# Delta rule: root of beta folded into K and V, Q kept as convolved, 16x16 inverses on VectorE by way of a DMA relayout, attention half of the output projection ahead of the scan

## The chip, the cores and the metric

The kernel runs on one core of a Trainium2 chip. The metric is the device time of one execution in microseconds. The engines spoken of here are TensorE (PE: products and transpositions), VectorE (DVE), ScalarE (ACT), GpSimd (POOL) and the queue of SyncE (SP), from which most transfers are issued. All tensors are float32. In the trace one float32 product shows as two records of TensorE, one transposition as one record.

## The reference, cut to what matters

A block of 512 tokens, width 1024: RMSNorm, one input projection, sliding-window attention beside a gated delta rule, one output projection, then a mixture of 32 experts with 4 per token. The change touches the delta rule (4 heads of 128, chunks) and the output projection:

```python
u = rms_norm(h);  aq,ak,av,dq,dk,dv,dz,db,da = split(u @ w_in)
q,k,v = split(silu(causal_conv4(concat(dq,dk,dv))))      # per channel
q = l2_norm(q) * 128**-0.5;  k = l2_norm(k)              # per head
beta = sigmoid(db);  g = cumsum(-exp(a_log) * softplus(da + dt_bias))
decay = exp(g_i - g_j) for j <= i, else 0
lower = strict_tril((k*beta) @ k.T * decay)
u, w  = solve(I + lower, [v*beta, k*beta*exp(g)])        # triangular
intra = (q @ k.T) * decay
scan: v_new = u - w @ S;  o = (q*exp(g)) @ S + intra @ v_new
      S = S*exp(g_last) + (k*exp(g_last-g)).T @ v_new
o = rms_norm(o) * silu(dz)
h = h + concat(attention, o) @ w_out                     # then the experts
```

The kernel works with chunks of 128 tokens in the delta rule (four chunks c = 0..3, four heads each).

## The kernel before

One function writes out each engine's program; semaphores join them. The stages with their times in the profile:

- 0 to 88 us: norm of the input and the token-major part of the projection, in slabs of weight columns (`SLABS`, L30) that SP loads: attention q, k, v into AQ, and z, beta, a into DZ.
- 88 to 200 us: the channel-major part. Twelve `conv_unit`s, one for each 128 channels of dq (0 to 3), dk (4 to 7) and dv (8 to 11), each of 8 products 128x512. They run in a loop of turns `for i in range(CHU + 2)` that PE, ACT and DVE each have in their own program (PE before L693, ACT L471, DVE L1112). In turn i PE computes conv_unit(i), the attention products and transpositions of the chunk of that turn, and transposes the tile of turn i-2 back to token-major order (L750, four transpositions into the bank XP). DVE runs the four taps of the convolution (L1060, L1064), softmax pieces and silu. ACT runs the sigmoid (L486), the exponentials of attention (L491, L492), the copy of the transposed probabilities PT (L499), the copy of XP into QTM, KTM or VTM (L505), the copy of the attention output into CAT (L509) and the squares for the norms of q and k (L455, ACT `square`, spread over turns 6 to 10 by `NORM_AT`). After its use of every second conv tile PE passes a small identity transposition (`slab_used`) that tells SP a weight buffer is free; there are 11 of them in the program.
- 200 to 258.6 us: `prepare(c)` for each chunk: the cumulative decay along a row (grow), transpositions of KH, KB, QN and QE (L673) with ACT copies, the products KHT·KBT and KHT·QNT (`li`), exponentials of the differences on ACT (L466), the decayed triangles LT and INT on DVE (L1105, L1108). The first two chunks are prepared in turns 12 and 13. From 236 us on the 128x128 triangle is inverted by doubling, `LEVELS = [2, 4, 8, 16, 32, 64]`, with four steps (one for each chunk) at each level. One step is: product p1 on PE, copy on ACT (L525 to L529), product p2 on PE, update on DVE (L1157 to L1173); POOL makes the masked triangle CT of the next level (L337).
- 258.6 to 276.2 us: in this profile the levels 16, 32 and 64 (12 steps).
- 276.2 to 308.7 us: `uw(c)` and the scan over the four chunks. The attention half of the output projection of the first 128 tokens (8 products 128x512, `early_outproj`) is put between the scan's products, 2, 1, 1, 1 and 3 at a time.
- 308.7 to 365.4 us: the rest of the output projection, eight units (t, half): 4 products for t = 0, 8 products for t = 1, 2, 3; between them transpositions for the norm, router logits and top 4.
- 365.4 to 393.3 us: the lists of tokens for each expert. 393.3 to 1403.6 us: the experts, 81 blocks of 32 rows, weights streamed by the SP queue.

## Time and profile before

| | us |
|---|---|
| runs | 1400.71, 1407.35, 1401.35 (median 1401.35) |
| profiled execution | 1405.41, of which the span of the trace is 1403.6 |
| busy share of the span | PE 88%, DVE 36%, POOL 22%, ACT 15% |
| chain that ended last | PE 42%, DMA 42%, DVE 6%, issue 5% |
| mean granted TensorE clock | 0.944 |

Most of the span is the experts' stage, where the transfer engines are nearly always busy. A row of a timeline gives the start in us from the span's start, the length, the engine, the line, and in brackets the idle time of the engine just before it and what it waited for. "W" is any part of the two large buffers. "PEclk" is the granted TensorE clock, 1.00 for 2.4 GHz and 0.50 for 1.2 GHz.

### The profile page before, as it was taken

To read this page: it belongs to the slowest core of one execution; us is meant where nothing else is said; L and a number is where in the kernel's file an instruction comes from. 1 tells how busy PE (TensorE), PEld (TensorE's weight loads), DVE (VectorE), ACT (ScalarE), POOL (GpSimd) and SP (SyncE) were. 2 spreads that over 40 slices of the span, in tenths; PEclk is the share of its full clock that TensorE was granted. 3 is DMA by queue.
4 is the path that set the end of the run, shared out by engine and by line. 5 is a ranking of instruction groups with operands and counts; after the bars stand their busy time and mean duration, and the time that the engine had idled before them with its cause. 6 is when DMAs were issued, how large, how long until landed. Compare 5 with 4: busy or idle time off the path is not lost.

```text
span 1403.6 us, 30963 instructions
## 1 busy us (share of the span) xinstructions
PE 1233.0 (88%) x12241; PEld 593.2 (42%) x12242; DVE 507.3 (36%) x1200; ACT 215.8 (15%) x436; POOL 309.8 (22%) x412
## 2 busy tenths in 40 slices
PE   7989988999879988797889799997988677799887
PEld 6864548975533333232324233432433222243333
DVE  1236865642523333233233333332333322243332
ACT  3135545232100000000000000000000000000000
POOL 3000016300022222222222222332222222132222
PEclk9999999899779999998989999999999988899999
DMA  5221010239688999999999999999999999999991
GB/s 187 67 73 60 31 60 1 61 116 383 247 343 332 418 418 418 418 416 416 419 416 416 417 371 392 411 410 418 418 418 416 417 421 422 420 418 360 418 419 33
DMA packets 63059, 446.06 MB, mean 318 GB/s; under 512 B 12625, under 2 KB 33049, under 8 KB 38449
## 3 DMA queue, kind: packets, MB, share of 16 engines
q1 hardware_dynamic: 46272, 424.58, 73.2%
q0 software_dynamic: 15600, 16.81, 5.6%
q10 hardware_dynamic: 1152, 4.19, 0.7%
q8 instruction: 24, 0.39, 0.1%
q14 instruction: 11, 0.08, 0.0%
HBM read 435.11 MB, written 14.81 MB: 321 GB/s over the span
## 4 chain that ended last, share of the span: by engine, by line
PE 42%; DMA 42%; DVE 6%; issue 5%; ACT 2%; POOL 1%; SPq 1%; POOLq 1%; DVEq 1%; ACTq 0%
DMA BDN<-in_expert_b_down 20%; PE PS L601 18%; DMA XG<-hn_scratch,IDXC 17%; PE PS L945 14%; PE PS L958 5%; DMA out<-Y,IDXS 3%; PE PSC L601 3%; DVE XT L1281 2%; DVE GU L1290 1%; POOL IDXC L368 1%; DMA W<-in_w_in 1%; SPq L199 1%; PE PS L750 0%; DVEq L1327 0%; DVE BDN L1306 0%
## 5 line engine op out<-in xcount | busy, mean ns | idle before, releaser
L945 PE MATMUL PS<-W,XT 128*32 128x512 f32 x5184 | 601.0, 617 | 125.7 <-DVE XT L1281 115.3
L945 PEld LDWEIGHTS PS<-W,XT 128*32 128x32 f32 x5184 | 168.4, 113 | 518.5 <-issue 399.0
L958 PE MATMUL PS<-W,AT 128*32 128x256 f32 x5184 | 294.6, 379 | 1.2 <-DVE AT L1301 1.2
L601 PE MATMUL PS<-W 128*128 128x512 f32 (+7 forms) x994 | 267.9, 429 | 3.0 <-issue 0.7
L958 PEld LDWEIGHTS PS<-W,AT 128*32 128x32 f32 x5184 | 169.5, 110 | 145.7 <-issue 47.8
L601 PEld LDWEIGHTS PS<-W 128*128 128x128 f32 (+2 forms) x994 | 166.4, 199 | 85.2 <-issue 73.7
L1290 DVE TENSOR_TENSOR GU<-PS,BGU 128x512 f32<-128x512 f32 x81 | 56.0, 692 | 353.7 <-PE PS L945 350.1
L386 POOL DMA_INDIRECT out<-Y,IDXS x81 | 130.1, 1606 | 102.7 <-ACT Y L590 95.9
L590 ACT ACTIVATE Y<-SIG,ident 128x256 f32<-128x256 f32 x81 | 41.3, 510 | 619.4 <-DMA out<-Y,IDXS 599.1
L371 POOL DMA_INDIRECT XG<-hn_scratch,IDXC x82 | 88.0, 1074 | 73.8 <-POOL IDXC L368 67.8
L382 POOL COPY IDXS<-IDX 128x1 uint32 (+1 forms) x81 | 14.9, 185 | 361.8 <-DMA out<-Y,IDXS 361.5
L1281 DVE STREAM_TRANSPOSE XT<-XG 128x256 f32<-128x256 f32 x82 | 52.9, 646 | 83.3 <-DMA XG<-hn_scratch,IDXC 83.2
L584 ACT ACTIVATE SIG<-GU 128x256 f32<-128x256 f32 x81 | 33.8, 418 | 313.2 <-DVE GU L1292 307.7
L368 POOL COPY IDXC<-IDX 128x1 uint32 (+1 forms) x82 | 29.8, 364 | 232.7 <-DVE XT L1281 215.7
L1305 DVE LOAD_MASK_SELECT BGU<-BGU x32 | 0.4, 14 | 203.4 <-DMA BDN<-in_expert_b_down 201.3
L1301 DVE STREAM_TRANSPOSE AT<-GU 128x256 f32<-128x256 f32 x81 | 52.9, 653 | 34.9 <-PE PS L958 32.3
L601 PE MATMUL PSC<-W 128*128 128x64 f32 (+5 forms) x376 | 48.6, 294 | 7.4 <-DVE W L1259 5.0
L601 PEld LDWEIGHTS PSC<-W 128*128 128x128 f32 (+2 forms) x376 | 45.2, 210 | 14.2 <-DVE W L1263 5.1
L331 POOL TENSOR_TENSOR W<-W,SM 128x512 f32<-128x512 f32 x4 | 5.5, 1382 | 194.3 <-DVE W L1097 194.3
L1298 DVE SCALAR_TENSOR_TENSOR GU<-GU,SIG 128x256 f32<-128x256 f32 x81 | 34.4, 425 | 2.8
L1296 DVE TENSOR_TENSOR SIG<-SIG,GU 128x256 f32<-128x256 f32 x81 | 33.9, 419 | 0.0
L1310 DVE TENSOR_TENSOR SIG<-PS,BDN 128x256 f32<-128x256 f32 x81 | 31.0, 382 | 3.8 <-PE PS L958 3.8
(243 smaller groups left out, 594.1 us busy)
## 6 DMA issues: line engine op xcount, KB each, us to landing
W<-in_expert_w_gate_up SPq DMA_DIRECT2D x128, 2048.0 KB
W<-in_expert_w_down SPq DMA_DIRECT2D x64, 2048.0 KB
W<-in_w_in SPq DMA_DIRECT2D x9, 1024.0 KB, 6.3
W<-in_x SPq DMA_DIRECT2D x8, 512.0 KB, 5.0
W<-in_w_in SPq DMA_DIRECT2D x2, 1040.0 KB, 5.4
W<-in_w_out SPq DMA_DIRECT2D x1, 2048.0 KB, 7.6
W<-in_w_out SPq DMA_DIRECT2D x2, 1024.0 KB, 9.9
out<-W ACTq DMA_DIRECT2D x4, 512.0 KB, 9.8
```

What stands on the lines that cost most here:

```text
L368: g.tensor_copy(IDXC[:, 0:1], IDX[:, bass.ds(at, 1)]).then_inc(S_("idx_cur"), 1)
L371: g.indirect_dma_start(out=XG[:, :], out_offset=None, in_=hn_d, in_offset=bass.IndirectOffsetOnAxis(ap=IDXC[:, 0:1], axis=0), bounds_check ...
L386: g.indirect_dma_start(out=acc_d, out_offset=bass.IndirectOffsetOnAxis(ap=IDXS[:, :], axis=0), in_=Y[:, :], in_offset=None, compute_op=ALU ...
L590: a.activation(Y[:, :], SIG[:, :], ACT.Copy, scale=GATEB[:, bass.ds(at, 1)]).then_inc(S_("ys_ready"), 1)
L601: return pe.matmul(o, l, r, start=st, stop=sp_)
L945: last = pe.matmul(GPS[32 * j:32 * j + 32, :].rearrange("p (g n) -> p g n", g=2), XT[:, 32 * k:32 * k + 32], rhs, start=(k == 0), stop=(k ...
L958: last = pe.matmul(DPS[32 * j:32 * j + 32, :], AT[:, 32 * k:32 * k + 32], DNW[p][:, k, j * QW:(j + 1) * QW], start=(k == 0), stop=(k == KD ...
L1281: v.transpose(XTV, XGV).then_inc(S_("xt_ready"), 1)
L1290: tt(GU[:, :], GPS, BGU[p][:, :], ALU.add).then_inc(S_("gu_evac"), 1)
L1296: tt(SIG[:, :], SIG[:, :], GU[:, 0:QW], ALU.mult).then_inc(S_("glu"), 1)
L1298: stt(out=GU[:, 0:QW], in0=GU[:, QW:2 * QW], scalar=1.0, in1=SIG[:, :], op0=ALU.add, op1=ALU.mult).then_inc(S_("act_ready"), 1)
L1301: v.transpose(ATV, ACTV).then_inc(S_("at_ready"), 1)
```

## The change

- `SLABS` brings the K channels before the Q channels; beta and a have their own columns (BA). `TILE_OF` maps turns to channel tiles: turns 0 to 3 are K, 4 to 7 Q, 8 to 11 V.
- The matrix k·beta·kᵀ becomes symmetric: the root of beta is multiplied into K (KA, with the L2 norm, `keys`) and into V (VA, four scaled ACT copies for each turn from 10 on). One transposed copy (KAT) serves both sides.
- Q stays channel-major (QT), unnormalised; silu writes it there. The sum of its squares is made by ACT `square_q` and PE products of one column against ONES (`qss_ps`), in turns 6 to 9 where there were transpositions; the scale is applied to the scan's output.
- `prepare(c)` starts at turn `PREP = 10`. For each chunk there are one set of transpositions and two sets of products.
- `LEVELS = [16, 32, 64]`. The inverses of the 128 diagonal 16x16 blocks (8 blocks, 4 chunks, 4 heads) come from DVE: eight DMAs put the blocks in DRAM so that each partition can read one block, one DMA loads them, fifteen elimination steps of two linked DVE operations each invert all, one DMA stores and eight DMAs bring them back into T.
- The attention half of the output projection, for all tokens, is computed as eight `att_unit`s of 4 products and added to the residual: five ahead of the levels, three inside them (after steps 3, 7 and 11). `early_outproj` is gone, and each unit of the output projection has 4 products.
- The 11 identity transpositions are gone (SP waits for `proj_ps`). The first expert's weights are asked for after the scan's last output.

The core of the diff:

```diff
-SLABS = [(0, 256), (256, 256), (512, 256), (2304, 260), (2564, 260)] + [(768 + 256 * i, 256) for i in range(6)]
-SLABW = 260
+SLABS = [(0, 256), (256, 256), (512, 256), (2304, 256), (2560, 264)] + [(768 + 256 * i, 256) for i in (2, 3, 0, 1, 4, 5)]
+SLABW = 264
+TILE_OF = [4, 5, 6, 7, 0, 1, 2, 3, 8, 9, 10, 11]
...
-LEVELS = [2, 4, 8, 16, 32, 64]
+LEVELS = [16, 32, 64]
...
-                    sp.wait_ge(S_("slab_used"), n - NSL + 1)
+                    m = n - NSL
+                    sp.wait_ge(S_("proj_ps"), NT * (m + 1) if m < 5 else TOKU + 2 * (m - 4))
...
-            wo_v = w_out[512:1024, :].rearrange("(k p) n -> p k n", p=P)
-            sp.dma_start(WO1, wo_v).then_inc(S_("wo_in"), 16)
-            sp.wait_ge(S_("qn_ready"), NT)
-            sp.wait_ge(S_("vb_ready"), NT)
             for kv in range(KV):
                 sp.dma_start(WO0[kv * 64:kv * 64 + 64, :, :],
                              w_out[kv * 256:kv * 256 + 256, :].rearrange("(h d) n -> d h n", h=HP)).then_inc(S_("wo_in"), 16)
-            sp.wait_ge(S_("kv_ps"), 2)
-            sp.wait_ge(S_("o_ps"), 2)
-            for t in range(NT - 1):
+            for t in range(NT):
                 sp.dma_start(H[t], x[t * P:(t + 1) * P, :]).then_inc(S_("res_in"), 16)
-            sp.wait_ge(S_("dn_out"), 2)
+            sp.wait_ge(S_("li"), 2 * NT - 1)
+            for i in range(8):
+                at = slice(16 * i, 16 * i + 16)
+                sp.dma_start(sys_d[at, :].rearrange("s (r j) -> r s j", r=16),
+                             LTS[at, :, :, at].rearrange("r c h j -> r (c h) j")).then_inc(S_("sys_moved"), 16)
+            sp.wait_ge(S_("sys_moved"), 16 * 8)
+            sp.dma_start(SYS, sys_d).then_inc(S_("sys_moved"), 16)
+            sp.wait_ge(S_("sys_done"), 1)
+            sp.dma_start(inv_d, SYT).then_inc(S_("sys_moved"), 16)
+            sp.wait_ge(S_("t_zero"), NT)
+            sp.wait_ge(S_("sys_moved"), 16 * 10)
+            for i in range(8):
+                at = slice(16 * i, 16 * i + 16)
+                sp.dma_start(TS[at, :, :, at].rearrange("r c h j -> r (c h) j"),
+                             inv_d[at, :].rearrange("s (r j) -> r s j", r=16)).then_inc(S_("sys_moved"), 16)
+            sp.wait_ge(S_("li"), 2 * NT)
+            sp.wait_ge(S_("qet"), NT)
+            sp.dma_start(WO1, w_out[512:1024, :].rearrange("(k p) n -> p k n", p=P)).then_inc(S_("wo_in"), 16)
             sp.dma_start(FW, rep(norm_ffn_w)).then_inc(S_("res_in"), 16)
             sp.dma_start(RW, router_w.rearrange("(k p) n -> p k n", p=P)).then_inc(S_("res_in"), 16)
             sp.dma_start(RB, rep(router_b)).then_inc(S_("res_in"), 16)
             sp.dma_start(FWT, norm_ffn_w.rearrange("(k p) -> p k", p=P), allow_slow_non_contiguous=True).then_inc(S_("res_in"), 16)
+            sp.wait_ge(S_("att_proj"), 2 * NT)
+            dn_part(0, 0, [0])
+            sp.wait_ge(S_("bias_zeros"), 4)
+            biases(0, 0)
+            sp.wait_ge(S_("o_ps"), NT)
...
-                g.tensor_tensor(h4(B[c]["CT"]), h4(B[c]["LT"]), bm(MSK[lv + 1], HD), ALU.mult).then_inc(S_("ct"), 1)
+                g.wait_ge(S_("li"), 2 * c + 2)
+                g.tensor_tensor(h4(B[c]["CT"]), h4(B[c]["LT"]), bm(MSK, HD), ALU.mult).then_inc(S_("ct"), 1)
...
+                g.tensor_tensor(h4(B[c]["KBEG"]), h4(B[c]["KA"]), bc(EG[:, 4 * c:4 * c + 4], P), ALU.mult).then_inc(S_("k_scaled"), 1)
+            for c in range(NT - 1):
+                g.tensor_tensor(h4(B[c]["KTE"]), h4(B[c]["KA"]), bc(EGD[:, 4 * c:4 * c + 4], P), ALU.mult).then_inc(S_("k_scaled"), 1)
...
+                if 6 <= i < 10:
+                    square_q(i - 6)
+                if 10 <= i:
+                    hd = i - 10
+                    a.wait_ge(S_("st_ps"), 5 + hd)
+                    for t in range(NT):
+                        ins = a.activation(B[t]["VA"][:, hd * P:(hd + 1) * P], XP[:, t * P:(t + 1) * P], ACT.Copy, scale=SB[:, 4 * t + hd:4 * t + hd + 1])
+                    ins.then_inc(S_("tm_evac"), 1)
...
+                if i in (6, 7):
+                    square_k(2 * i - 12)
+                    square_k(2 * i - 11)
+                if i == 8:
+                    a.wait_ge(S_("meansq"), NT + 2)
+                    a.activation(SB, BETA, ACT.Sqrt)
+                    a.activation(RSK, SSK, ACT.Sqrt).then_inc(S_("sqrt"), 1)
+                    a.wait_ge(S_("sqrt"), NT + 2)
+                if i >= PREP:
+                    prepare(i - PREP)
...
             def prepare(c):
                 if c:
                     pe.wait_ge(S_("dsub"), c)
+                    pe.wait_ge(S_("eg_row"), c)
...
                 if c:
-                    li(c - 1)
-                dt(c, 3, "QE", "qe_ready", c + 1)
+                    products(c - 1)
+            def products(c):
+                pe.wait_ge(S_("dt_ready"), c + 1)
+                if c:
+                    pe.wait_ge(S_("li"), 2 * c)
+                headwise(PS[2], "li_ps", B[c]["KAT"], B[c]["KAT"])
+                for h in range(HD):
+                    hs = slice(h * P, (h + 1) * P)
+                    last = mm(PS[3][:, hs], B[c]["KAT"][:, hs], QT[:, h, c * P:(c + 1) * P], True, True)
...
-                if 2 <= i:
+                if 6 <= i < 10:
+                    hd = i - 6
+                    pe.wait_ge(S_("sqq"), hd + 1)
+                    if hd == 0:
+                        pe.wait_ge(S_("tm_evac"), 4)
+                    for t in range(NT):
+                        last = mm(XP[:, 4 * t + hd:4 * t + hd + 1], SQQ[hd % 2][:, t * P:(t + 1) * P], ONES[:, 0:1], True, True)
+                    last.then_inc(S_("qss_ps"), 1)
+                elif 2 <= i:
                     u = i - 2
                     pe.wait_ge(S_("silu"), u + 1)
-                    if u:
+                    if u == 0:
+                        pe.wait_ge(S_("cw_evac"), 1)
+                    elif u < 4:
                         pe.wait_ge(S_("tm_evac"), u)
+                    elif u == 8:
+                        pe.wait_ge(S_("q_scale"), 1)
                     else:
-                        pe.wait_ge(S_("cw_evac"), 1)
+                        pe.wait_ge(S_("tm_evac"), u - 4)
                     for t in range(NT):
                         last = pe.transpose(XP[:, t * P:(t + 1) * P], ST[u % 2][:, t * P:(t + 1) * P], ident[:, :])
                     last.then_inc(S_("st_ps"), 1)
...
+                if i >= PREP:
+                    prepare(i - PREP)
+            products(NT - 1)
+            def att_unit(n):
+                t, half = n // 2, n % 2
+                if n == 0:
+                    pe.wait_ge(S_("wo_in"), 16 * 2)
+                    pe.wait_ge(S_("conv"), 4 * CHU)
+                if n >= 2:
+                    pe.wait_ge(S_("h_att"), n - 1)
+                for k in range(4):
+                    last = mm(PS[half], CAT[:, k, t * P:(t + 1) * P], WO0[:, k, half * 512:half * 512 + 512], k == 0, k == 3)
+                last.then_inc(S_("att_proj"), 1)
+            for n in range(5):
+                att_unit(n)
+            pe.wait_ge(S_("dt_ready"), NT)
             pe.wait_ge(S_("dsub"), NT)
+            pe.wait_ge(S_("eg_row"), NT)
+            pe.wait_ge(S_("tm_evac"), 8)
+            pe.wait_ge(S_("sys_moved"), 16 * 18)
...
+                if m in (3, 7, 11):
+                    att_unit(5 + m // 4)
...
-            def early_outproj(count):
-                for _ in range(count):
-                    half, k = early.pop(0)
-                    mm(PS[half], CAT[:, k, 0:P], WO0[:, k, half * 512:half * 512 + 512], k == 0, False)
...
-                    last = mm(PS[n % 2], CAT[:, k, t * P:(t + 1) * P], w[:, half * 512:half * 512 + 512], k == 0, k == KD - 1)
+                for k in range(4, KD):
+                    last = mm(PS[n % 2], CAT[:, k, t * P:(t + 1) * P], WO1[:, k - 4, half * 512:half * 512 + 512], k == 4, k == KD - 1)
...
+            def keys(c):
+                tt(h4(B[c]["KA"]), KTM[:, c, :, :], bc(RSK[:, 4 * c:4 * c + 4], P), ALU.mult).then_inc(S_("ka_ready"), 1)
...
+            def att_add(n):
+                t, half = n // 2, n % 2
+                if half == 0:
+                    v.wait_ge(S_("res_in"), 16 * NT)
+                v.wait_ge(S_("att_proj"), n + 1)
+                hh = H[t][:, half * 512:half * 512 + 512]
+                tt(hh, hh, PS[half], ALU.add).then_inc(S_("h_att"), 1)
...
+                if i > PREP:
+                    decayed(i - PREP - 1)
+                if i >= PREP:
+                    differences(i - PREP)
+            decayed(NT - 1)
+            att_add(0)
+            v.wait_ge(S_("sys_moved"), 16 * 9)
+            v.wait_ge(S_("t_zero"), NT + 2)
+            LOW = SYS.rearrange("s (r j) -> s r j", r=16)
+            INV = SYT.rearrange("s (r j) -> s r j", r=16)
+            for k in range(15):
+                n, w = 15 - k, k + 1
+                part = SYP[:, 0:n * w].rearrange("s (r j) -> s r j", r=n)
+                link(tt(part, bc(LOW[:, k, k + 1:16], w), bm(INV[:, k, 0:w], n), ALU.mult))
+                ins = tt(INV[:, k + 1:16, 0:w], INV[:, k + 1:16, 0:w], part, ALU.subtract)
+                if k < 14:
+                    link(ins)
+                else:
+                    ins.then_inc(S_("sys_done"), 1)
+                if k == 7:
+                    att_add(1)
+            att_add(2)
+            att_add(3)
+            v.wait_ge(S_("sys_moved"), 16 * 18)
+            for b in B:
+                v.transpose(b["U"], b["T"]).then_inc(S_("u_init"), 1)
+            att_add(4)
             for m in range(len(LEVELS) * NT):
```

TensorE in turn 6. L601 and L623 are the product helper `mm`; PS and PSC are PSUM banks. Before:

```order
L601 MATMUL PS<-W 128x512 [waits conv,slab_in2]
L601 MATMUL PS<-W 128x512 x7
L601 MATMUL PS<-W 64x256 [waits att_out,pt_ready]
L601 MATMUL PS<-W 64x256
L601 MATMUL PSC<-W 128x128 [waits shifted]
L601 MATMUL PSC<-W 128x128 x3
L740 MATMUL PS<-ident,W 128x128 [waits pt_ready,pnorm]
L740 MATMUL PS<-ident,W 128x128 x3
L750 MATMUL PS<-ident,W 128x128 [waits tm_evac,silu]
L750 MATMUL PS<-ident,W 128x128 x3
```

The same place on TensorE now:

```order
L623 MATMUL PS<-W 128x512 [waits conv,slab_in2]
L623 MATMUL PS<-W 128x512 x7
L623 MATMUL PS<-W 64x256 [waits att_out,pt_ready]
L623 MATMUL PS<-W 64x256
L623 MATMUL PSC<-W 128x128 [waits shifted]
L623 MATMUL PSC<-W 128x128 x3
L758 MATMUL PS<-ident,W 128x128 [waits pt_ready,pnorm]
L758 MATMUL PS<-ident,W 128x128 x3
L623 MATMUL PS<-W 128x1 [waits tm_evac,sqq]
L623 MATMUL PS<-W 128x1 x3
```

The last two rows are other work with another wait: four one-column products that wait for the squares of Q (`sqq`) stand where four transpositions waited for silu and for the evacuation of the turn before.

ScalarE in the same turn, with the sigmoid of the turn first (L486, now L503). Before:

```order
L486 ACTIVATE W<-W 128x512 [waits conv]
L491 ACT_TABLE_LOAD
L491 ACTIVATE W<-W 128x512 [waits shifted]
L492 ACTIVATE SM<-SM 128x4
L499 ACTIVATE W<-PS 128x512 [waits pv_ps,pt_ps]
L505 ACTIVATE W<-PS 128x4x128 [waits st_ps]
L509 ACTIVATE W<-PS 128x4x64 [waits pv_ps]
L455 ACTIVATE W<-W 128x512 [waits z_done,tm_evac]
```

ScalarE in turn 6 now:

```order
L503 ACTIVATE W<-W 128x512 [waits conv]
L508 ACT_TABLE_LOAD
L508 ACTIVATE W<-W 128x512 [waits shifted]
L509 ACTIVATE SM<-SM 128x4
L516 ACTIVATE W<-PS 128x512 [waits pv_ps,pt_ps]
L480 ACTIVATE W<-W 128x512 [waits silu]
L531 ACTIVATE W<-PS 128x4x64 [waits pv_ps]
L475 ACTIVATE W<-W 128x512 [waits z_done,tm_evac] x2
```

The square of Q (L480) stands in the place of the copy of XP (L505), behind the sigmoid, the exponentials and the copy of PT of the same turn.

TensorE between the products of the last chunk and the first step of the levels. Before:

```order
L601 MATMUL PS<-W 128x128 [waits li,dt_ready]
L601 MATMUL PS<-W 128x128 x7
L766 MATMUL PS<-ident,W 128x128 [waits u_init]
L766 MATMUL PS<-ident,W 128x128 x3
L766 MATMUL PS<-ident,W 128x128 [waits u_init]
L766 MATMUL PS<-ident,W 128x128 x3
L601 MATMUL PSC<-W 128x64 [waits t_ready,ct,dsub,dt_ready]
L601 MATMUL PSC<-W 128x64 x3
```

The same place now, behind the products of the last chunk:

```order
L623 MATMUL PS<-W 128x512 [waits conv,wo_in]
L623 MATMUL PS<-W 128x512 x7
L623 MATMUL PS<-W 128x512 [waits h_att]
L623 MATMUL PS<-W 128x512 x3
L623 MATMUL PS<-W 128x512 [waits h_att]
L623 MATMUL PS<-W 128x512 x3
L623 MATMUL PS<-W 128x512 [waits h_att]
L623 MATMUL PS<-W 128x512 x3
L623 MATMUL PSC<-W 128x64 [waits tm_evac,sys_moved,eg_row,ct,dsub,dt_ready]
L623 MATMUL PSC<-W 128x64 x3
```

Five units of the attention half stand there now, and the first product of the levels waits for `sys_moved`, the relayout. Before, this product opened level 2; now it opens level 16.

## Rows read from the trace of the kernel before

**Rows 1.** Windows: stretch, length; busy PE PEld DVE ACT POOL; PEclk, DMA share, GB/s.
```profile
200.42:258.60 58.18, 47.03 (x374) 44.61 (x373) 36.78 (x56) 30.41 (x72) 37.93 (x32) 0.91 0.16 34
258.60:276.19 17.59, 16.63 (x265) 15.91 (x264) 12.78 (x31) 4.17 (x12) 0.53 (x1) 0.85 0.05 12
276.19:308.75 32.56, 30.90 (x190) 25.49 (x189) 13.58 (x27) 11.80 (x22) 0.00 (x0) 0.87 0.22 68
308.75:365.40 56.65, 56.65 (x190) 29.57 (x190) 16.10 (x43) 9.03 (x19) 1.40 (x9) 1.00 0.72 289
393.30:1403.60 1010.30, 875.45 (x10368) 337.88 (x10368) 317.69 (x809) 75.12 (x162) 255.94 (x324) 0.95 0.97 395
```

**Rows 2.** Timeline of PE, turns 6 to 9: start, length, operation, count.
```profile
159.75 0.60 PE L750 MATMUL PS<-ident,W 128*128 128x128 f32 x4
160.19 7.03 PE L601 MATMUL PS<-W 128*128 128x512 f32 x16
167.06 0.27 PE L698 MATMUL PS<-ident 128*128 128x128 f32 x1
...
168.99 0.60 PE L750 MATMUL PS<-ident,W 128*128 128x128 f32 x4
...
177.46 0.60 PE L750 MATMUL PS<-ident,W 128*128 128x128 f32 x4
...
185.55 0.66 PE L750 MATMUL PS<-ident,W 128*128 128x128 f32 x4
```

**Rows 3.** Timeline of ACT in the same turns.
```profile
161.91 1.28 ACT L491 ACT_TABLE_LOAD   x1
163.21 0.63 ACT L491 ACTIVATE W<-W 128x512 f32<-128x512 f32 x1
...
164.32 0.59 ACT L505 ACTIVATE W<-PS 128x512 f32<-128x512 f32 x1
...
165.06 0.64 ACT L455 ACTIVATE W<-W 128x512 f32<-128x512 f32 x1
...
173.45 0.59 ACT L505 ACTIVATE W<-PS 128x512 f32<-128x512 f32 x1
...
180.64 0.59 ACT L505 ACTIVATE W<-PS 128x512 f32<-128x512 f32 x1
...
188.65 0.58 ACT L505 ACTIVATE W<-PS 128x512 f32<-128x512 f32 x1
```

**Rows 4.** Timeline of PE, two pauses: idle time and its cause in brackets.
```profile
98.64 0.63 PE L656 MATMUL PS<-ident,W 128*128 128x128 f32 x4 [2.98 <-ACT W L447]
...
204.82 0.63 PE L750 MATMUL PS<-ident,W 128*128 128x128 f32 x4 [3.89 <-ACT W L505]
```

**Rows 5.** Windows behind these pauses, columns as in Rows 1.
```profile
100.40:107.00 6.60, 6.60 (x15) 3.29 (x16) 5.08 (x13) 3.51 (x5) 0.00 (x0) 0.50 0.00 0
206.00:216.10 10.10, 8.05 (x39) 7.37 (x38) 4.95 (x6) 8.10 (x21) 6.66 (x6) 0.50 0.00 0
```

**Rows 6.** Timeline of DVE: small operations, each linked to the one before.
```profile
377.36 0.17 DVE L1253 CAST W<-W 128x16 int32<-128x16 f32 x1
377.57 0.17 DVE L1254 TENSOR_SCALAR W<-W 128x16 int32<-128x16 int32 x1
```

**Rows 7.** DMA issues of the page: KB each, median us to landing.
```profile
W<-W SPq DMA_DIRECT2D x6, 32.0 KB, 1.9
...
SM<-in_norm_ffn_w SPq DMA_DIRECT2D x1, 4.0 KB, 3.7
```

**Rows 8.** Timeline of SP, one DMA issue.
```profile
60.50 0.60 SPq L240 DMA_DIRECT2D W<-W  x1
```

**Rows 9.** Timeline of PE: the first level-16 step, products of 128 columns.
```profile
230.99 1.95 PE L601 MATMUL PS<-W 128*128 128x128 f32 x16
...
258.51 1.06 PE L601 MATMUL PSC<-W 128*128 128x64 f32 x8
...
276.19 3.78 PE L601 MATMUL PS<-W 128*128 128x128 f32 x16
```

397 lines of the change are left out of this document (172 added, 225 removed).

## The prediction

> **What bounds the kernel now.** I read the windows by stage first [rows 1]. Experts: 1010.3 us at a DMA share of 0.97, so transfers bound it; the change leaves that stage alone, and I let its start shift it one for one. Everything ahead of it has a DMA share far below 1, and TensorE is busy for 47.0 of 58.2 us behind the last projection product, for 16.6 of 17.6 in the last three levels, for 30.9 of 32.6 in the scan and for all 56.65 in the output projection. There the sum is made on TensorE: a product taken out counts in full, and so does a wait. Next come the timelines of TensorE and ScalarE in turns 6 to 9 [rows 2, 3], where waits of TensorE change, and then two pauses with what the granted clock did after them [rows 4, 5]. The change moves about as much on TensorE's path forward as it takes off, so small waits decide.
>
> Prices: eight products 128x512 run from 160.19 to the next start at 167.06, 6.87 us, so 0.86 each [rows 2]; a unit of four costs 3.44. "TensorE paused" below means that its next row starts later than before.
>
> **The change part by part.** All sums go against the profiled execution: 1405.41 us, a span of 1403.6 and 1.8 around it.
>
> *A, the one-column products.* In turns 6 to 9 TensorE had transpositions whose inputs were ready. Now it waits for `square_q` of the same turn, and that stands on ScalarE behind the sigmoid, the exponentials and the PT copy of that turn, where the copy of XP stood. In turn 6 the attention transpositions end at 159.75, and L505 starts at 164.32 [rows 2, 3]. The square takes that place: 164.32 + 0.64 (L455, [rows 3]) = 164.96, a wait of 5.2. Turn 7: 173.45 + 0.64 − 168.99 = 5.1. Turn 8: 180.64 + 0.64 − 177.46 = 3.8. Turn 9: 188.65 + 0.64 − 185.55 = 3.7, plus a table load of 1.30 (161.91 to 163.21, [rows 3]), because the roots of K stand in turn 8 and the sigmoid's table is then fetched only once the convolution of turn 9 is done: 5.0. The lag is counted from the turn's own convolution, so it doesn't shrink when a turn starts later. Sum **+19.1**. Behind the waiting products stands the next conv_unit, and DVE's taps wait for it: nothing hides this.
>
> The Trainium skill ("ScalarE: Activation LUTs", "What ACT_TABLE_LOAD costs") has 1283 ns for the load and some 1380 ns more to drain, 2.66 us for a switch. The trace agrees with the load (1.28) but has the next instruction 1.30 after its start; by the page turn 9 would wait 1.4 longer and the sum would be 1.4 higher.
>
> *B, their own price.* No one-column product is in the trace. Above: eight products of 128 columns take 1.95, four 0.98. Below: nothing. The nearest rows say that width hardly matters: four products of 64 columns are 1.06 with the overlap of their last [rows 9]. I take 0.86. They replace four transpositions of 0.44 (159.75 to 160.19, [rows 2]): **+1.7** for four turns (−1.8 to +2.2).
>
> *C.* Eleven identity transpositions go, each a row of 0.27 that the next row overlaps; 0.11 apiece, **−1.2**.
>
> *D, the clock behind a pause.* After a pause of 2.98 us at 95.66 the granted clock was 0.50 (1.2 GHz) from 100.40 to 107.00; after one of 3.89 it was 0.50 from 206.0 to 216.1 [rows 4, 5]. TensorE was busy for all 6.60 us of the first, so 3.3 were lost; in the second 8.05 busy, 4.0 lost. The new pauses are 3.8 to 5.2 long. Four by 3.3 is 13.2; I take **+11**, as turns 8 and 9 already have fewer attention products. Ends: 0 (the clock stays up) and +16 (four by 4.0).
>
> *E, end of the projection to the first level-16 step.* Before, 58.2: from 200.4 to 258.5 [rows 1, 9]. Now two of four chunks are prepared within the turns, with a third of the transpositions and ACT copies. After the last product come taps, sigmoid and silu (about 4.5), then three rounds of ScalarE work, in each four V copies, one exponential row, four exponentials, one copy: two of 0.58 and eight of a quarter tile, for which I take 0.29 (estimate, half of 0.58), and four hand-overs, 5.4. LT(3) at about +20.9. Then the relayout, all in series: eight issues at 0.64 apiece (0.60 and a gap, [rows 8]) 5.1 and 2.1 to land [rows 7]; one load 2.0; 30 linked operations of DVE at 0.24, a little over the 0.21 from start to start of small ones [rows 6], 7.2, and 0.7 for one addition between them; one store 2.2; eight DMAs back 5.1 and 1.9, the first transposition 0.7: 27.0. Start of the levels at +47.9: **−10.3**. The five att_units (17.2 busy) lie beside the relayout and cost nothing here; TensorE then stops for some 5 us. If a leg takes 3.7 to land, as FWT did [rows 7], four legs are 6.5 later; if the small legs overlap their issues fully, 4 less. Range −14 to −4.
>
> The nearest rows to such legs are the two landings just used; I go by 1.9 for 32 KB, since FWT is cut into single elements, and by the other the sum is 6.5 higher. Here the Trainium skill speaks against the change: "DMA: Bandwidth & Descriptors" ("Specifications") wants pieces of 512 bytes or more for full rate, and the blocks move in runs of 64 bytes. By that rule the legs lie nearer to the slow end, so the sum would be up to 6.5 higher; no row here has so many short runs.
>
> *F, the levels 16 to 64.* Before 17.6 [rows 1]. Now three att_units stand inside: 3 × 3.44 = 10.3. They cover waits of TensorE (17.6 − 16.6 = 1.0 and a bit in the hand-overs): −1.4. The clock was 0.85 on average in that stretch and should stay up for longer between dense units: −1.5. The first steps run at half clock behind the 5 us pause: +3, by D. **+10.4**. If the clock stays low for longer, another +7.
>
> *G, the scan.* Before 32.56 [rows 1]. Eight products leave: of their 6.9 not all was on the path, as some filled waits. Removing the ones at the head and tail gives 1.9 + 0.3 + 1.4 = 3.6. uw(0) and uw(1) ran at half clock before: eight products 3.78 where 1.95 is full speed [rows 9], so 3.5 for both come back if the clock is up by then, which the units between the levels make likely. **−7.1**, −3.6 if it is low.
>
> *H, the output projection.* Busy 56.65 of 56.65, clock 1.00 [rows 1]. Six units lose four products: 6 × 3.44 = **−20.7**. VectorE is busy for 16 us and ScalarE for 9 in that stretch, so no engine is late next, and the transfers to scratch are waited for in no product.
>
> *Rest.* The lists and the experts are the same: 0. POOL's work gets less and lies beside the relayout. On SP the weights of the first experts are still asked for at the scan's end. Before, the transfers of the output projection took 0.72 of 56.65 = 41 us [rows 1]; now a 2 MB part of about 5 us goes ahead, and 36 us stand against an output projection of 56.65 − 20.7 = 36. That just fits. Each microsecond by which it doesn't is one more before the experts, 0 to 3.
>
> Sum: 19.1 + 1.7 − 1.2 + 11 − 10.3 + 10.4 − 7.1 − 20.7 = **+2.9**. From the median of the runs, 1401.35, that is 1404.3; I say 1404.5. The profiled execution itself lay 4 us above the median.
>
> **The rivals.** What this kernel's measurement can tell from no change is about 0.5%, 7 us.
>
> 1. *Forecast: what A and D cost is about what H, E and G give.* 1390 to 1411 with its own terms. Chance 0.42 for a time within 7 us of before; the rest of its spread goes into the shares of 2 and 3.
> 2. *Slower: the pause before the levels leaves TensorE at half clock through level 16 and the units.* Place: the wait for `sys_moved`. A level-16 step is eight products of 64 columns, each four 1.06 [rows 9]; at half clock four steps cost up to 7 more, of which F has 3: +4. The att_unit behind them doubles, +3.4; the other levels +2; the scan doesn't get its 3.5 back: 1404.5 + 13 = about 1417. For it: the second pause above gave ten microseconds at 0.50, and 276.19 is at half clock after levels that kept TensorE 95% busy [rows 1, 5, 9]. Against it: the att_units are dense. It decides once the relayout is later than the fifth unit by more than some 4 us. Relayout legs at 3.7 make it sooner and add to it. Chance 0.36.
> 3. *Faster: the clock isn't taken away by pauses with dense products between them.* D falls away (−11) and F's 1.5: 1392; with legs that overlap, 1388. For it: between the pauses TensorE runs 9 us without a gap. Against it: both rows of [rows 5] follow such stretches. Chance 0.17.
> 4. *The squares arrive in time.* Were ScalarE able to run `square_q` before the sigmoid's wait, A and D would vanish: about 1374. The order of ScalarE's instructions forbids it, as the wait of the sigmoid on `conv` stands ahead. 0.05.
>
> **How the numbers follow.** Faster by over 0.5%: cases 3 and 4, 0.22. Within: 0.42. Slower: 0.36. The time is that of the likeliest. The range reaches to the other cases: below to 1390, which leaves out case 4 and the lower half of case 3; above to 1419, which takes in case 2 and leaves out only slow legs together with a low clock.
>
> **What would show it.** On TensorE in turns 6 to 9, pauses of about 5, 5, 4 and 5 us released by ScalarE's square, and a clock of 0.50 after each; the last projection product ends at about 230 instead of 200.4 (19.1 + 1.7 − 1.2 + 11 = +30.6). The last LT 21 us behind it, the first level-16 product 48 us behind it, the levels 28 us long, scan 25, output projection 36. The experts start at 396 to 397 instead of 393.3, and their stage stays at 1010. Wrong would be: waits in the turns under 2 us, a relayout over 33 us, an experts' stage that changes by more than 2 us because the first weights come late.

## The result, and the profile after

The changed kernel takes 1414.84 us (median of seven runs, 1412.73 to 1418.29), the kernel before on the same chip 1402.99 (1400.71 to 1407.35): a ratio of 1.0084, 95% interval 1.0067 to 1.010. It is slower by 11.9 us. The forecast was +3 with a range of 1390 to 1419: the range held, the likeliest case (no change that can be told) did not come. The profiled execution has a span of 1414.0 against 1403.6.

The stages of the changed kernel, in the view of windows with the columns of [rows 1]. The boundaries are the same events as there:

```profile
232.77:281.52 48.75, 36.09 (x154) 23.75 (x152) 22.42 (x52) 13.01 (x33) 17.98 (x20) 0.89 0.09 13
281.50:308.24 26.74, 26.01 (x281) 17.98 (x281) 15.27 (x35) 5.67 (x14) 0.00 (x0) 0.94 0.31 103
308.24:334.14 25.90, 20.49 (x174) 19.52 (x172) 12.82 (x29) 10.23 (x20) 0.00 (x0) 1.00 0.27 93
334.14:369.75 35.61, 35.49 (x132) 19.33 (x132) 12.66 (x32) 7.40 (x15) 1.14 (x8) 1.00 0.98 404
369.75:404.36 34.61, 23.18 (x125) 21.88 (x125) 20.17 (x70) 6.80 (x13) 1.95 (x4) 0.55 0.66 248
404.36:1414.00 1009.64, 877.75 (x10368) 354.44 (x10368) 318.49 (x809) 74.93 (x162) 255.72 (x324) 0.95 0.97 395
```

The fifth has no row in [rows 1]; in the trace of before it is this one (windows, same columns):

```profile
365.40:393.30 27.90, 19.53 (x119) 18.41 (x118) 14.93 (x52) 5.11 (x8) 1.70 (x3) 0.58 0.88 344
```

| stretch | before | after | difference | forecast |
|---|---|---|---|---|
| up to the last projection product | 200.4 | 232.8 | +32.4 | +30.6 |
| from there to the first level-16 product | 58.2 | 48.75 | −9.4 | −10.3 |
| levels 16 to 64 | 17.6 | 26.7 | +9.1 | +10.4 |
| scan | 32.6 | 25.9 | −6.7 | −7.1 |
| output projection | 56.65 | 35.6 | −21.0 | −20.7 |
| top 4 and lists | 27.9 | 34.6 | +6.7 | 0 |
| experts | 1010.3 | 1009.6 | −0.7 | 0 |
| sum | 1403.6 | 1414.0 | +10.4 | +2.9 |

One line is wrong by more than 2 us, and it is the one that was put at 0 without going through its waits.

The pauses in turns 6 to 9, timeline of TensorE of the changed kernel (in brackets the idle time and what ended it):

```profile
162.25 11.74 PE L623 MATMUL PS<-W 128*128 128x1 f32 x28 [5.07 <-ACT W L480]
...
180.30 11.25 PE L623 MATMUL PS<-W 128*128 128x1 f32 x28 [5.07 <-ACT W L480]
...
195.83 11.97 PE L623 MATMUL PS<-W 128*128 128x1 f32 x28 [3.69 <-ACT W L480]
...
212.92 11.39 PE L623 MATMUL PS<-W 128*128 128x1 f32 x24 [5.12 <-ACT W L480]
```

Each row begins with the one-column products and runs on into the next projection unit. Windows over the same four stretches, columns as above; the last but two is the granted clock:

```profile
162.25:174.00 11.75, 11.75 (x30) 5.87 (x30) 2.52 (x4) 2.54 (x4) 0.00 (x0) 0.73 0.00 0
180.30:191.50 11.20, 11.20 (x29) 5.60 (x29) 2.46 (x4) 2.54 (x4) 0.00 (x0) 0.76 0.00 0
195.83:207.80 11.97, 11.97 (x28) 5.74 (x28) 0.55 (x1) 1.83 (x4) 0.00 (x0) 0.71 0.00 0
212.92:224.30 11.38, 11.38 (x26) 5.84 (x27) 0.60 (x3) 0.21 (x1) 0.00 (x0) 0.70 0.87 184
```

TensorE is busy throughout and does less: the length times (1 − clock) is 3.2, 2.7, 3.5 and 3.4, together 12.7 us. With the pauses, 18.95, that is 31.7 of the 32.4. The 0.7 left is no price by itself but the remainder of three terms, read from the start of turns 6 and 10 in three traces (before, changed, and e1 below, where the pauses are gone):

```profile
192.91 0.60 PE L750 MATMUL PS<-ident,W 128*128 128x128 f32 x4
```

```profile
224.14 0.60 PE L780 MATMUL PS<-ident,W 128*128 128x128 f32 x4
```

```profile
155.66 8.51 PE L623 MATMUL PS<-W 128*128 128x1 f32 x28
...
190.47 0.60 PE L780 MATMUL PS<-ident,W 128*128 128x128 f32 x4
```

TensorE came to turn 6 earlier than before (157.0 against 159.75), −2.7. Turns 6 to 9 without the pauses take 34.8 (e1) against 33.2 before, +1.6 for the one-column products less two identity transpositions. Turn 10 now holds the preparation of the first chunk, +1.2 (8.6 against 7.4). And turns 6 to 9 of the changed kernel are 32.3 longer than those of e1, 0.6 more than pauses and half clock account for.

Why it pauses: the timeline of ScalarE in turn 6, and at the head of turn 9:

```profile
161.10 0.58 ACT L516 ACTIVATE W<-PS 128x512 f32<-128x512 f32 x1
161.58 0.62 ACT L480 ACTIVATE W<-W 128x512 f32<-128x512 f32 x1
...
210.42 1.28 ACT L503 ACT_TABLE_LOAD   x1 [12.74 <-issue]
211.72 0.63 ACT L503 ACTIVATE W<-W 128x512 f32<-128x512 f32 x1
```

The square (L480) ends at 162.20 and the one-column products start at 162.25. In turn 9 the table load stands between the convolution and the sigmoid; the next instruction starts 1.30 behind it, so the 1.4 us more that the Trainium skill ("ScalarE: Activation LUTs", "What ACT_TABLE_LOAD costs") has for the drain did not appear.

And the line that was put at 0: ScalarE in and behind the output projection, before and after (`hn_scratch` is the buffer in DRAM from which the experts gather their rows):

```profile
332.29 0.44 ACTq L572 DMA_DIRECT2D hn_scratch<-W  x1
...
348.96 1.06 ACT L562 ACTIVATE W<-W 128x1024 f32<-128x1024 f32 x1 [8.73 <-DVE W L1225]
```

```profile
350.82 0.43 ACTq L594 DMA_DIRECT2D hn_scratch<-W  x1
...
369.11 1.06 ACT L584 ACTIVATE W<-W 128x1024 f32<-128x1024 f32 x1 [13.43 <-DMA hn_scratch<-W]
```

ScalarE may square the third part of the rows (L584) only when the first part has left its buffer for scratch. That transfer was issued at 350.8 and landed 18.2 us later. Before, it landed 15.2 us after its issue, at 347.5, and ScalarE came to its third square at 348.96, when VectorE's addition was done: there were 1.5 us to spare. Now each unit of the output projection is shorter, and the addition is done about 10 us behind the issue instead of 16.7 (e2 below), so the same transfer is waited for. While it was on its way the DMA share was 0.99 in both kernels (windows, before and after):

```profile
332.29:347.50 15.21, 15.21 (x54) 8.12 (x53) 3.97 (x12) 2.64 (x6) 0.00 (x0) 1.00 0.99 395
```

```profile
350.80:369.00 18.20, 18.20 (x79) 10.93 (x78) 4.67 (x14) 2.66 (x6) 0.00 (x0) 1.00 0.99 400
```

The stage's mean share rose from 0.72 to 0.98 because the stage got shorter, not because this transfer met more traffic.

The relayout: timelines of SP and VectorE, and the page's DMA issues (KB each, median us to landing):

```profile
257.08 3.78 SPq L260 DMA_DIRECT2D sys_scratch<-W  x8
...
274.05 0.34 SPq L265 DMA_DIRECT2D inv_scratch<-W  x1
275.83 3.75 SPq L270 DMA_DIRECT2D W<-inv_scratch  x8
```

```profile
256.36 0.69 DVE L1132 TENSOR_TENSOR W<-PS,W 128x512 f32<-128x512 f32 x1 [4.51 <-PE PS L623]
...
264.13 0.71 DVE L1194 TENSOR_TENSOR W<-W 128x15 f32<-128x15 f32 x1 [2.15 <-DMA W<-sys_scratch]
...
266.89 0.19 DVE L1195 TENSOR_TENSOR W<-W 128x28 f32<-128x28 f32 x1
```

```profile
sys_scratch<-W SPq DMA_DIRECT2D x8, 16.0 KB, 1.7
W<-sys_scratch SPq DMA_DIRECT2D x1, 128.0 KB, 2.0
inv_scratch<-W SPq DMA_DIRECT2D x1, 128.0 KB, 1.7
W<-inv_scratch SPq DMA_DIRECT2D x8, 16.0 KB, 1.9
```

The first three operations of the inversion take 0.71, 0.97 and 0.97 us, the fourth, of the same kind, 0.19. The fourth starts when GpSimd's scaling of K is done (timeline of POOL):

```profile
263.78 3.04 POOL L363 TENSOR_TENSOR W<-W,SM 128x512 f32<-128x512 f32 x3
```

It is so in e1, e5, e6 and e7 too: the first short operation starts less than 0.1 us behind GpSimd's last. No run moves GpSimd's work, so that it is the cause is inferred from these traces. About 2 us of the relayout hang on it (2.8 from start to start for three, against 0.2 to 0.3 each later).

And TensorE ahead of the levels:

```profile
270.85 8.83 PE L623 MATMUL PS<-W 128*128 128x512 f32 x16 [2.79 <-DVE W L1141]
281.52 1.97 PE L623 MATMUL PSC<-W 128*128 128x64 f32 x16 [1.84 <-DMA W<-inv_scratch]
```

### The profile page after: what moved, and what is told of

It reads as the page before. It is cut to its first block, busy times and chain, and to the rows that moved or that the text cites. A ratio compares the mean times of both kernels' runs of the same rounds, so it can differ in the third digit from the quotient of the medians.

```text
span 1414.0 us, 30395 instructions
## 1 busy us (share of the span) xinstructions
PE 1219.0 (86%) x11990; PEld 585.7 (41%) x11991; DVE 498.4 (35%) x1213; ACT 202.2 (14%) x412; POOL 282.2 (20%) x377
## 4 chain that ended last, share of the span: by engine, by line
DMA 48%; PE 23%; DVE 6%; issue 5%; ACT 2%; SPq 1%; POOLq 1%; POOL 1%; DVEq 0%; ACTq 0%
DMA out<-Y,IDXS 18%; DMA XG<-hn_scratch,IDXC 14%; DMA BDN<-in_expert_b_down 14%; PE PS L968 11%; PE PS L623 6%; PE PS L981 4%; DVE XT L1342 2%; PE PSC L623 1%; DMA hn_scratch<-W 1%; ACT Y L612 1%; DVE GU L1351 1%; POOL IDXC L386 1%; SPq L208 0%; DVE W L1194 0%; DVE W L1195 0%
## 5 line engine op out<-in xcount | busy, mean ns | idle before, releaser
L968 PEld LDWEIGHTS PS<-W,XT 128*32 128x32 f32 x5184 | 179.1, 114 | 507.1 <-issue 391.9
L623 PE MATMUL PS<-W 128*128 128x512 f32 (+7 forms) x930 | 271.4, 454 | 28.2 <-ACT W L480 19.0
L981 PEld LDWEIGHTS PS<-W,AT 128*32 128x32 f32 x5184 | 175.7, 110 | 139.6 <-issue 45.5
L623 PEld LDWEIGHTS PS<-W 128*128 128x128 f32 (+1 forms) x930 | 164.3, 206 | 120.4 <-issue 80.9
L1362 DVE STREAM_TRANSPOSE AT<-GU 128x256 f32<-128x256 f32 x81 | 53.0, 654 | 32.0 <-PE PS L981 29.4
L343 POOL TENSOR_TENSOR W<-W 128x512 f32<-128x512 f32 x4 | 5.1, 1270 | 237.0 <-ACT W L484 237.0
L623 PE MATMUL PSC<-W 128*128 128x32 f32 (+5 forms) x280 | 37.7, 309 | 13.6 <-DVE W L1320 5.0
L623 PEld LDWEIGHTS PSC<-W 128*128 128x128 f32 (+2 forms) x280 | 35.0, 224 | 19.3 <-issue 5.2
```

Of the source, the lines that this page charges most:

```text
L623: return pe.matmul(o, l, r, start=st, stop=sp_)
L968: last = pe.matmul(GPS[32 * j:32 * j + 32, :].rearrange("p (g n) -> p g n", g=2), XT[:, 32 * k:32 * k + 32], rhs, start=(k == 0), stop=(k ...
L981: last = pe.matmul(DPS[32 * j:32 * j + 32, :], AT[:, 32 * k:32 * k + 32], DNW[p][:, k, j * QW:(j + 1) * QW], start=(k == 0), stop=(k == KD ...
L1362: v.transpose(ATV, ACTV).then_inc(S_("at_ready"), 1)
```

## The experiments

"Base" is the changed kernel, 1414.84 us. Ratios are to the kernel before, timed beside it on the same chip; their intervals are about 0.2% wide to either side, some 3 us. Base has 1.0067 to 1.0100. What a trace shows is one execution of each kernel.

### e1: the squares of Q at the head of ScalarE's turn

```diff
+                if 6 <= i < 10:
+                    square_q(i - 6)
                 if i < CHU:
                     a.wait_ge(S_("conv"), 4 * i + 4)
...
-                if 6 <= i < 10:
-                    square_q(i - 6)
```

> The changed kernel with one edit: in turns 6 to 9 ScalarE makes the square of Q at the head of its turn, ahead of the sigmoid's wait, and TensorE's order is as it was. Theory (the place of the square costs its four pauses and the half clock behind them): the pauses of 5.07, 5.07, 3.69 and 5.12 us and the 12.7 us lost at half clock go, the last projection product ends at about 201 instead of 232.8, time 1414.8 - 31.6 = about 1383. Rival 1 (the pauses go but the clock falls all the same): -19, 1396. Rival 2 (the wait only moves to DVE's taps or to the attention chain): over 1405.

Measured: 1385.42 us, ratio 0.9876 (0.9855 to 0.9897): −29.4 against base. All four pauses are gone and the last projection product ends at 199.11 instead of 232.77, −33.7, of which 1.4 stood before turn 6 already. So the order of one instruction on ScalarE cost more than the whole change lost, and with it in place the change is a gain. In these turns the theory's 31.6 came (32.3), in the whole time 29.4 (forecast 1383). Timeline of TensorE and window of the levels in e1:

```profile
219.13 14.98 PE L623 MATMUL PS<-W 128*128 128x128 f32 x40 [3.65 <-ACT W L490]
236.02 7.53 PE L623 MATMUL PS<-W 128*128 128x512 f32 x16 [1.91 <-DVE W L1141]
246.91 2.22 PE L623 MATMUL PSC<-W 128*128 128x64 f32 x16 [3.36 <-DMA W<-inv_scratch]
```

```profile
246.91:278.60 31.69, 30.98 (x281) 22.39 (x281) 15.24 (x35) 5.67 (x14) 0.00 (x0) 0.78 0.25 84
```

The levels take 31.7 us at a clock of 0.78, where base has 26.7 at 0.94, with the same products (x281). So 5 us of this trace's gain are missing there. Whether they are a price of the edit is a question for e9 below: its code is base's up to the scan, and its levels took 30.0.

### e2: four buffers for the normed rows

```diff
-        HN = [W1[:, 4096 + D * i:4096 + D * i + D] for i in range(2)]
+        HN = [W1[:, 4096 + D * t:4096 + D * t + D] for t in range(NT)]
...
-                if t >= 2:
-                    a.wait_ge(S_(f"hn_out{t % 2}"), 16)
```

> The changed kernel with four buffers for the normed rows (two of them in the place of z, which is done by then), so that ScalarE does not wait for the transfer to scratch before it takes the third. Theory (the stretch from the last output projection product to the experts grew from 27.9 to 34.6 us because that transfer now shares the DMA engines with the first expert's weights and lands 18 us after its issue): the wait of 13.4 us on ScalarE goes, that stretch is 28 again, time 1414.8 - 6.7 = about 1408. Rival (the experts' first gather waits for the same late transfers, or the stretch is longer since the clock is at half): -2 to 0, 1413 to 1415.

Measured: 1411.57 us, ratio 1.0049 (1.0030 to 1.0069): −3.3, between the theory's 1408 and the rival's 1413, and the ratio's interval just meets that of base. In its trace the square of the third part starts at 361.22 behind VectorE's addition, and the stretch of the lists is back at its length:

```profile
361.22 1.06 ACT L582 ACTIVATE W<-W 128x1024 f32<-128x1024 f32 x1 [5.29 <-DVE W L1284]
```

```profile
370.00:398.60 28.60, 21.37 (x128) 20.36 (x127) 15.73 (x53) 5.11 (x8) 1.70 (x3) 0.57 0.75 285
```

So the wait explains 6.0 of the 6.7 in that stretch. The transfer itself was as slow as in base (18.3 us). The experts' stage took 1011.2 in this profile against 1009.6; profiles of kernels with the same 81 blocks have it between 1007.5 and 1012.8, so why the median gained less than the stretch isn't settled by one trace.

### e3: unread products in the pauses

```diff
-                    pe.wait_ge(S_("sqq"), hd + 1)
                     if hd == 0:
                         pe.wait_ge(S_("tm_evac"), 4)
+                    for _ in range(4 if hd == 2 else 5):
+                        mm(XP[:, 16:S], UT[:, 0, 0:P], UT[:, 1, 16:S], True, True)
+                    pe.wait_ge(S_("sqq"), hd + 1)
```

> The changed kernel with 5, 5, 4 and 5 products 128x496 that nobody reads, put where TensorE pauses in turns 6 to 9. The waits for the squares stay. Theory (the half clock follows the pauses): the clock stays at 1.00 in these turns, 12.7 us come back, about 1402; the ends of the pauses do not move. Rival 1 (the clock falls for another reason): 0, 1415. Rival 2 (only part of it: a pause of under 1 us is enough): -3 to -8.

Measured: 1410.51 us, ratio 1.0050 (1.0030 to 1.0070): −4.3. The first turn's window and the levels:

```profile
162.28:170.88 8.60, 8.60 (x30) 4.11 (x30) 2.50 (x4) 2.55 (x4) 0.00 (x0) 1.00 0.00 0
```

```profile
268.79:298.82 30.03, 29.33 (x281) 21.29 (x281) 15.24 (x35) 5.67 (x14) 0.00 (x0) 0.83 0.28 92
```

Where the pause is filled the clock is 1.00, and the same work takes 8.6 instead of 11.75. By turn 12 the kernel is 12.4 us ahead of base, as the theory has it (225.48 against 237.92). The levels of this trace are 3.3 longer than base's, at a clock of 0.83; e9, with none of these pauses filled, has the same 30.0 at 0.83, so this isn't shown to be a price of the filling. The expectation of 1402 for the whole is missed: in the profiled execution the experts start 9.7 earlier, and the median is 4.3 lower. That number lies in the range of the second rival (−3 to −8), but not for its reason: in the turns the clock did stay at 1.00. Where the other 8 us of the median went is open.

### e4: without the relayout

The 18 transfers and the inversion on VectorE are left out. This changes the data and with it the routing (80 blocks instead of 81), so only the stretch ahead of the levels is compared.

```diff
-            for k in range(15):
...
-            v.wait_ge(S_("sys_moved"), 16 * 18)
...
-            pe.wait_ge(S_("sys_moved"), 16 * 18)
+            pe.wait_ge(S_("t_zero"), NT + 2)
```

> The changed kernel without the relayout and without the inversion on VectorE: the 18 transfers and the 30 linked operations are left out, T stays zero, and the levels start behind the five attention units. What it measures is what the relayout costs beyond what the attention units hide. Theory (in series 24.5 us from the last triangle to the first level-16 product, of which the units can cover 17.2): -6 to -8 and up to 2 more from a clock that stays up, about 1407. Rival (the units are themselves paced by the additions on VectorE and fill the whole stretch): -2 to 0. Rival (the relayout is hidden but for the hand-over): -1 to -3.

Measured: 1416.43 us, ratio 1.0097 (1.0076 to 1.0119). Timeline of TensorE:

```profile
256.45 20.78 PE L609 MATMUL PS<-W 128*128 128x128 f32 x56 [3.65 <-ACT W L476]
277.06 1.90 PE L609 MATMUL PSC<-W 128*128 128x64 f32 x16
```

From the products of the last chunk to the first level-16 product: 20.6 us, in base 254.18 to 281.52, 27.3. The relayout costs 6.7 beyond what five attention units hide, in the range of the theory (6 to 8). The total, forecast at 1407, says nothing on it, as the experts have other work.

### e5: e1 and e2 together

> The changed kernel with both edits: squares of Q at the head of ScalarE's turn, and four buffers for the normed rows. Theory (the two costs are independent): 1385.4 - 3.3 (what the buffers gave in the medians) to 1385.4 - 6.0 (what they gave in their own stretch), so 1379.5 to 1382. Rival (the experts' stage starts earlier than its weights let it, and gives the six back): 1385.

Measured: 1381.11 us (1375.43 to 1381.47), ratio 0.9835 (0.9813 to 0.9858): −4.3 against e1, which ran on another chip; the intervals of the two ratios just overlap (e1: 0.9855 to 0.9897). That fits two costs that add up (1379.5 to 1382), and not the rival's 1385, within this spread.

### e6: e5 with the pauses ahead of the levels filled

```diff
+            pe.wait_ge(S_("tm_evac"), 8)
+            for _ in range(3):
+                mm(XP, SL[1][:, 0, 0:P], UT[:, 1, :], True, True)
             products(NT - 1)
...
+            for _ in range(4):
+                mm(XP, CAT[:, 0, 0:P], WO0[:, 0, 0:512], True, True)
             pe.wait_ge(S_("sys_moved"), 16 * 18)
```

> As e5_both, and three products that nobody reads ahead of the products of the last chunk, four ahead of the levels, where TensorE pauses 3.65 and 3.36 us. With early squares the clock is at half for about 14 us from 248 on, in the levels, against 3.4 + 3.4 us there in the changed kernel, and the levels take 31.7 instead of 26.7. Theory (these pauses bring the half clock): levels 25 to 27, -5 against e5_both, 1375 to 1377. Rival (the clock falls there whatever TensorE does ahead of it): 0 to +1.

Measured: 1377.49 us, ratio 0.9820 (0.9804 to 0.9836): −3.6 against e5, the intervals of the ratios overlap.

```profile
252.88:277.90 25.02, 24.31 (x282) 17.12 (x280) 12.43 (x31) 5.67 (x14) 0.00 (x0) 1.00 0.23 73
```

The levels take 25.0 at a clock of 1.00 (31.7 at 0.78 in e5), with no pause directly ahead of them. 6.7 us is what the low clock cost in e5's levels. 1.4 went into the unread products themselves: the levels start 28.8 behind the products of the last chunk, in e5 27.4. A half clock didn't vanish altogether: TensorE now paused 3.23 ahead of the fourth attention unit, and from 238.5 on the clock was at half for 6.8 us, beside the relayout, where it cost little. The two traces can't be compared as wholes: this one had also lost 3.0 us by the last projection product and 2.7 at half clock behind the pauses of 1.43 and 1.28 after it, which e5 had without a fall of the clock.

### e7: seven attention units under the relayout

```diff
+        ATT_BANK = [0, 1, 2, 3, 6, 7, 0, 1]
...
-            for n in range(5):
+            for n in range(7):
                 att_unit(n)
...
-                if m in (3, 7, 11):
-                    att_unit(5 + m // 4)
+                if m == 3:
+                    att_unit(7)
```

VectorE's additions move behind the inversion in the same way.

> As e5_both, but seven of the eight attention units stand ahead of the levels, in six banks so that they wait for no addition, and only one inside the levels. Leaving the relayout out showed that it is 6.7 us longer than five units: it has room for two more. Theory: levels start at most 1 us later, are 6.2 shorter (two units), and the pause ahead of them and its half clock go: -6 to -9 against e5_both, 1372 to 1375. Rival (the units inside the levels were hidden in waits there, or the relayout slows down): -3 to +2.

Measured: 1373.14 us, ratio 0.9778 (0.9756 to 0.9800): −8.0 against e5, and 29 us under the kernel before. Timeline of TensorE, and the window of the levels:

```profile
224.16 27.74 PE L622 MATMUL PS<-W 128*128 128x128 f32 x72 [3.65 <-ACT W L491]
```

```profile
251.74:271.97 20.23, 19.34 (x265) 16.43 (x264) 12.64 (x31) 5.23 (x13) 0.00 (x0) 0.85 0.63 218
```

No pause is left between the products of the last chunk and the levels, and the levels start 27.6 us behind them, as in e5 (27.4). Two units moved there for nothing, and the levels are 11.5 shorter than in e5: about 7.5 for the work of the two units, and 4 for the clock (31.7 us at 0.78 lose 7.0, 20.2 at 0.85 lose 3.0). The clock in their first steps was 1.00; a half clock came later, from 265.5 to 276.5, at the end of the levels and in the first products of the scan.

### e8: e7 with the stretch of the lists filled

```diff
+            unread(1)
             logits(3)
+            unread(1)
...
+            unread(5)
             for t in range(NT):
                 pe.wait_ge(S_("t1_ready"), t + 1)
```

> As e7_seven_ahead, and products that nobody reads in the stretch between the output projection and the experts: one ahead of the last logits, one ahead of the counts, five where TensorE waits 4.99 us for VectorE. In that stretch the clock was at half for 27 us in every kernel of this series. Theory (its pauses hold the clock down): the products of the lists run at full clock and up to 8 us come back, -4 to -8 against e7, 1365 to 1369. Rival (the clock stays low in a stretch of narrow products however its pauses are filled, and the added products cost their time): 0 to +3.

Measured: 1374.10 us, ratio 0.9779 (0.9758 to 0.9801): +1.0 against e7 with the same ratio, no gain.

```profile
334.66:360.07 25.41, 20.84 (x138) 16.13 (x137) 15.51 (x53) 5.11 (x8) 1.70 (x3) 0.86 0.85 322
```

The clock came back (0.86, in e7 0.60 over 28.2 us; at half for 10.2 us, where the other traces have 27 to 34), against the rival; but the stretch got only 2.8 shorter, and the medians show nothing of it. The theory was right on the clock and wrong on its worth. In the chain that ended last, about 8.5 of these 25.4 us are on TensorE; the rest is VectorE, GpSimd and the gather.

### e9: the first weights after the first scratch transfer

```diff
             sp.wait_ge(S_("o_ps"), NT)
+            sp.wait_ge(S_("hn_out0"), 16)
             gu_part(0, 0, range(4))
```

> The changed kernel with the first expert's weights asked for only when the first normed rows have landed in scratch, so that this transfer has the DMA engines to itself. Theory (the weights in flight made it land 18 us after its issue): it lands in under 9 us, ScalarE does not wait for it ahead of the third part, and the stretch up to the lists is some 6 us shorter; the weights come some 28 us later, and the experts' first blocks wait for them, so the time is 1414.8 - 6 + 0 to 20, 1409 to 1429. Rival (the landing is slow for itself, as it gathers rows with a stride): it takes 15 us or more still.

Measured: 1419.35 us, ratio 1.0093 (1.0065 to 1.0121). The scratch transfers of this kernel up to 362 us, from the view of one tensor, and the first weights on SP:

```profile
DMA to landing us min/median/max: 3.6/10.1/16.6
```

```profile
360.79 2.44 SPq L215 DMA_DIRECT2D W<-in_expert_w_gate_up  x5
```

The first transfer, with no weights in flight, was issued at 357.15 and landed in 3.6 us (DMA share meanwhile 0.73); the second, issued at 361.75 with the weights in flight, took 16.6 (0.96). The third square started at 367.31 behind VectorE's addition, as forecast. But the later transfers now met the weights: the fourth square waited 5.12 us for the second, the last took 22.1 us and landed at 403.74, and the first gather took 7.3 (3.1 in base). So the stretch of the lists is 38 us long instead of 6 shorter, and TensorE stood idle for 9.15 us ahead of the experts, whose first product came at 414.13. The time lies within the 1409 to 1429 forecast and can't be told from base.

Up to the scan this kernel is base, so its trace is a second look at the levels:

```profile
284.54 1.97 PE L624 MATMUL PSC<-W 128*128 128x64 f32 x16 [2.56 <-DMA W<-inv_scratch]
```

```profile
284.54:314.58 30.04, 29.33 (x281) 21.25 (x281) 15.25 (x35) 5.65 (x14) 0.00 (x0) 0.83 0.24 82
```

The same code took 26.7 us there in one execution and 30.0 in another.

## Why the prediction was right and wrong

- **A, the pauses: right, in place, cause and size.** 5.2, 5.1, 3.8 and 5.0 were forecast, 5.07, 5.07, 3.69 and 5.12 came, and e1 removed them with one edit on ScalarE.
- **D, half clock behind them: right in kind, a little low.** +11 forecast, 12.7 in the windows, 12.4 in e3. Rival 3 (the clock isn't taken away) is out. B and C together were forecast at 0.5. What belongs to them in turns 6 to 9 is +1.6; the lead of 2.7 up to turn 6 and the 1.2 of the first chunk's preparation had no terms of their own. That +30.6 came so near 32.4 is in part luck.
- **E: right in sum, by two errors.** The last triangle stood 23.6 us behind the last projection product, not 20.9 (the terms as written, 4.5, three rounds of 3.5 and 5.4, give 20.3); from there the relayout took 25.2, not 27.0. Issues were quicker (eight in 3.78, not 5.1) and the 30 operations slower (9.9 with the addition, not 7.9, as the first three take 0.7 to 1.0 apiece while GpSimd is at work; the prediction had GpSimd "beside the relayout" at no cost). All legs landed in 1.7 to 2.0 us (medians): the slow end that was drawn from the Trainium skill ("DMA: Bandwidth & Descriptors", "Specifications", pieces of 512 bytes or more for full rate) was not seen in runs of 64 bytes. The relayout's share on the path is 6.7 (e4).
- **F, G and H: right in size**, each within 1.3 us. F's +3 for first steps at half clock did not come as written: they ran at full clock, and the half clock met the first attention unit inside the levels (5.2 us instead of 3.6). G came as written: uw(0) and uw(1) ran at full clock.
- **What failed is a sentence in H and the "Rest" after it:** "the transfers to scratch are waited for in no product", and 0 for the lists. That no engine would be late was read from busy times (16 and 9 us), which say nothing on a transfer that is waited for. The trace of before had the transfer at 15.2 us, with 1.5 to spare before its buffer was needed; shorter units took that away, and the landing grew to 18.2. ScalarE waited 13.4 for it, and the stretch of the lists grew by 6.7. e2 shows the wait as the cause; e9 shows that the landing is long because of the weights in flight, which was so before, too. This is most of the 7.5 us between +2.9 and +10.4. Of the 10.3 between 1404.5 and 1414.84 another 1.6 is the level to which the sum was added: the median of before was 1401.35 then and is 1402.99 with more runs.
- **Rival 2** had the sign and the size, but not the place: in base the levels' first steps ran at full clock. The clock was at half for 3.4 us each from about 240, 254 and 271 ahead of the levels and from 294.5 within them, and they took 26.7. Its mechanism is real in other traces. Where TensorE paused 2.56, 2.90, 3.01 and 3.36 us directly ahead of the levels (e9, e3, e5, e1), the clock fell in their first steps and they took 30.0 to 31.7; behind 1.84 and 1.60 (base, e2) and with no pause there (e4, e6, e7, e8) those steps ran at full clock. In base the half clock of 271 slowed the units ahead (8.83 us, in e1 7.53), which shortened the pause. So base's mild levels are partly chance: e9 is the same code. No run changes that pause alone.
- **Rival 4** was rightly held impossible for the change as written; e1 makes it true, and its forecast of 1374 for that case was 11 too low. In e1's trace the lists are 6.5 us and the levels 3.7 above their forecast; another 4 is the profiled execution of before, which lay that far above the median to which the sum was added, and smaller terms took 3 to 4 off.

So the change holds a gain of 21 us (e5) that was spoilt by the position of one square on ScalarE and by two buffers too few; with two attention units moved as well it is 29 (e7).

## What to carry to other kernels

When an instruction takes the place of another, compare what each waits for in its engine's own order: a consumer that used last turn's product and now uses this turn's pays the whole turn's latency, and again in clock. Shorten a stage, and look at every transfer in it that something waits for: how long it took to land in the trace, under the traffic of that moment, and how much time was left before it was needed (here 15.2 of 16.7 us). Busy times and a stage's mean DMA share don't show it. Then look for the gap that has just been opened and move independent products into it.
